# Moving the RWKV gate projection behind the recurrence, and one weight split behind the norm's scaling

### What does this kernel compute?

```python
g = jax.nn.sigmoid(gl) @ g2
...
mean = jnp.mean(y, axis=-1, keepdims=True)
var = jnp.mean(jnp.square(y - mean), axis=-1, keepdims=True)
y = (y - mean) * lax.rsqrt(var + RW_GN_EPS)
y = y * ph(ln_w) + ph(ln_b)
y = y + jnp.sum(r * k * r_k.astype(F32), axis=-1, keepdims=True) * v
return (y.reshape(b, s, RW_WIDTH) * g).astype(proj.dtype)
...
h = h + mix                  # mix = concat([o_a, o_b]) @ w_out
h = h + conv_glu(rmsnorm_2(h, ffn_norm[i]), ...)
```

### What does the change do?

The gate projection leaves the recurrence: all eight slots now hold output rows of groups 2 and 3, and the gate's matmuls come right after the recurrence into banks 2 and 3. The copy of the gate by ScalarE is gone; VectorE applies scale, norm weight, norm bias and bonus in four products per half, and multiplies by the gate straight from PSUM. Behind the variance sums TensorE now has four output rows, where it had seven. Apart from this, the split of chunk `co + 7` (the fourth of the FFN) moves on both engines from ahead of the norm's root and scaling to the start of the FFN's first pair, on VectorE ahead of `scale_early`.

```diff
@@ ScalarE
                 def pair(q, par, cu, cg, first=False, second=False):
+                    if not first or f == 2:
+                        split_hi(cu.ahead())
                     if not first:
-                        split_hi(cu.ahead())
                         gate(q - 1, 1 - par)
...
-            for b in range(2):
-                act.wait_ge(g_proj, b + 1)
-                nc.scalar.activation(slot[4][:, 2 * b:2 * b + 2, :],
-                                     ps[:, 3, :].rearrange("p (b t) -> p b t", b=2), ACT.Copy).then_inc(g_out, 1)
             act.wait_ge(ch_y, 1)
...
             split_hi(Chunk(co + 3).ahead())
-            split_hi(Chunk(co + 4).ahead())
             root_norm(N_FF2)
@@ VectorE
                 def pair(q, par, cu, cg, first=False):
+                    if not first or f == 2:
+                        split_lo(cu.ahead())
                     if first:
                         for i in range(2):
                             scale_early(n, i, c0 + i, i)
-                    else:
-                        split_lo(cu.ahead())
...
-                if 1 <= c < 3:
-                    dve.wait_ge(g_out, c)
-                    for k in (2 * c - 2, 2 * c - 1):
-                        nc.vector.scalar_tensor_tensor(out=slot[9][:, k, :], in0=slot[9][:, k, :], scalar=col("rw_lnb", k),
-                                                       in1=slot[4][:, k, :], op0=ALU.add, op1=ALU.mult).then_inc(bonus_made, 1)
...
-            dve.wait_ge(yc_made, 2)
-            for k in range(RBLK):
-                own.mark(nc.vector.scalar_tensor_tensor(out=slot[15][:, k, :], in0=slot[12][:, k, :],
-                                                        scalar=col("rw_lnw", k), in1=slot[4][:, k, :], op0=ALU.mult,
-                                                        op1=ALU.mult))
-            dve.wait_ge(bonus_made, 6)
             for b in range(2):
+                dve.wait_ge(y_rstd, b + 1)
+                for k in (2 * b, 2 * b + 1):
+                    own.mark(nc.vector.scalar_tensor_tensor(out=slot[15][:, k, :], in0=slot[12][:, k, :],
+                                                            scalar=col("rw_lnw", k), in1=slot[14][:, k, :], op0=ALU.mult,
+                                                            op1=ALU.mult))
                 own.wait()
-                dve.wait_ge(y_rstd, b + 1)
-                y = slot[15][:, 2 * b:2 * b + 2, :]
-                link(nc.vector.tensor_tensor(y, y, slot[14][:, 2 * b:2 * b + 2, :], ALU.mult))
-                nc.vector.tensor_tensor(y, y, slot[9][:, 2 * b:2 * b + 2, :], ALU.add).then_inc(ro_made, 1)
+                for k in (2 * b, 2 * b + 1):
+                    own.mark(nc.vector.scalar_tensor_tensor(out=slot[15][:, k, :], in0=slot[15][:, k, :],
+                                                            scalar=col("rw_lnb", k), in1=slot[9][:, k, :], op0=ALU.add,
+                                                            op1=ALU.add))
+                own.wait()
+                dve.wait_ge(g_proj, b + 1)
+                nc.vector.tensor_tensor(slot[15][:, 2 * b:2 * b + 2, :], slot[15][:, 2 * b:2 * b + 2, :],
+                                        ps[:, 2 + b, :].rearrange("p (b t) -> p b t", b=2), ALU.mult).then_inc(ro_made, 1)
...
             split_lo(Chunk(co + 3).ahead())
-            split_lo(Chunk(co + 4).ahead())
             root(N_FF2)
@@ TensorE
+            fill = [(g, k) for g in (2, 3) for k in range(4)]
...
-                if c < 2:
-                    gate_rows(2 * c)
-                else:
-                    out_rows(2, 2 * c - 4)
+                out_rows(*fill[2 * c])
...
-                if c < 2:
-                    gate_rows(2 * c + 1)
-                else:
-                    out_rows(2, 2 * c - 3)
+                out_rows(*fill[2 * c + 1])
...
             last.then_inc(ch_y, 1)
-            out_rows(3, 0)
-            out_rows(3, 1)
+            for b in range(RBLK):
+                for k in range(2):
+                    last = plain(half(2 + b // 2, b % 2), lora_w[:, 2 + k, P * b:P * b + P], gl[:, k, :], k == 0, k == 1)
+                if b % 2:
+                    last.then_inc(g_proj, 1)
             head_sums(0, 12, h_mean, y_mean, lambda b: pe.wait_ge(y_made, b // 2 + 1) if b % 2 == 0 else None)
-            out_rows(3, 2)
-            out_rows(3, 3)
-            out_rows(0, 0)
+            for k in range(4):
+                out_rows(0, k)
             head_sums(0, 13, h_mean, y_var, lambda b: pe.wait_ge(y_sq, b // 2 + 1) if b % 2 == 0 else None)
-            for k in range(1, 4):
-                out_rows(0, k)
             for k in range(4):
                 out_rows(1, k)
```

More of the change, by code:

```diff
@@ L303, in build @@
             sem(n) for n in ("ch_x", "ch_xs", "ch_u", "ch_us", "ch_s", "ch_st", "ch_y")]
-        y_made, y_mean, yc_made, y_sq, y_var, y_rstd, g_proj, g_out, ro_made, ro_hi, ro_lo = [
-            sem(n) for n in ("y_made", "y_mean", "yc_made", "y_sq", "y_var", "y_rstd", "g_proj", "g_out", "ro_made", "ro_hi",
+        y_made, y_mean, yc_made, y_sq, y_var, y_rstd, g_proj, ro_made, ro_hi, ro_lo = [
+            sem(n) for n in ("y_made", "y_mean", "yc_made", "y_sq", "y_var", "y_rstd", "g_proj", "ro_made", "ro_hi",
                              "ro_lo")]
```

### Where does the old version spend its time?

The page is one execution under the profiler, slowest core; times in us unless marked ns, Lnnn a source line. Parts: engine busy times, 40 slices in busy tenths (PEclk is TensorE's granted clock), DMA queues, the critical chain, the costliest instruction groups (busy, mean ns, idle before and its releaser), DMA issues.

```text
span 1326.5 us, 29295 instructions
## 1 busy us (share of the span) xinstructions
PE 1301.6 (98%) x12212; PEld 1269.2 (96%) x12212; DVE 914.5 (69%) x1296; ACT 756.9 (57%) x981; POOL 44.1 (3%) x37
## 2 busy tenths in 40 slices
PE   9999999999999999999999999999999999999997
PEld 8999999998999999999989899999999889999997
DVE  4779776488479876468746377666488879666556
ACT  6657665367657665357554266554376776554444
POOL 1010000010010000010000010000001001000000
PEclk9999999999999999999999999999999999999999
DMA  8455554545345555535401136553634335555520
GB/s 332 176 206 191 190 190 190 190 191 193 126 159 191 190 190 190 190 122 191 160 34 45 57 135 223 190 187 133 230 131 183 124 127 207 191 190 190 190 96 32
DMA packets 31980, 220.61 MB, mean 166 GB/s; under 512 B 3712, under 2 KB 3840, under 8 KB 6160
## 3 DMA queue, kind: packets, MB, share of 16 engines
q1 hardware_dynamic: 30672, 213.36, 44.3%
q0 software_dynamic: 784, 4.85, 1.1%
q10 hardware_dynamic: 432, 1.05, 0.2%
HBM read 218.20 MB, written 1.05 MB: 165 GB/s over the span
## 4 chain that ended last, share of the span: by engine, by line
PE 85%; DVE 9%; ACT 4%; issue 1%; DMA 1%; POOL 0%; SPq 0%; DVEq 0%; ACTq 0%; POOLq 0%
PE ps L1845 21%; PE ps L1846 21%; PE ps L1847 21%; PE ps L1856 17%; DVE w_lo L1104 3%; PE ps L1851 2%; PE ps L1852 1%; PE ps L1853 1%; ACT w_hi L504 1%; DVE xt L1156 1%; PE ps L2067 1%; DMA raw<-stream 1%; DVE xA L1166 1%; DVE xB L1166 0%; DVE xB L1128 0%
## 5 line engine op out<-in xcount | busy, mean ns | idle before, releaser
L1104 DVE TENSOR_TENSOR w_lo<-raw,w_hi 128x2048 fp32r<-128x2048 f32 x197 | 449.5, 2287 | 147.1 <-ACT w_hi L504 146.7
L504 ACT ACTIVATE w_hi<-raw 128x2048 fp32r<-128x2048 f32 x197 | 375.9, 1913 | 171.1 <-PE ps L1847 165.1
L1845 PE MATMUL ps<-xB,w_hi 128*128 128x256 f32 x1120 | 314.3, 281 | 1.7 <-DVE up_acc L1230 1.7
L1846 PE MATMUL ps<-xB,w_hi 128*128 128x256 f32 x1120 | 312.8, 279 | 0.0
L1847 PE MATMUL ps<-xB,w_lo 128*128 128x256 f32 x1120 | 312.7, 279 | 0.0
L1845 PEld LDWEIGHTS ps<-xB,w_hi 128*128 128x128 f32 x1120 | 210.5, 188 | 3.2 <-DVE up_acc L1230 1.9
L1845 PE MATMUL ps<-xA,w_hi 128*128 128x256 f32 x744 | 211.0, 284 | 1.6 <-ACT ml_v L1020 1.1
L1846 PEld LDWEIGHTS ps<-xB,w_hi 128*128 128x128 f32 x1120 | 210.5, 188 | 0.1
L1847 PEld LDWEIGHTS ps<-xB,w_lo 128*128 128x128 f32 x1120 | 210.5, 188 | 0.0
L1846 PE MATMUL ps<-xA,w_hi 128*128 128x256 f32 x744 | 207.7, 279 | 0.0
L1847 PE MATMUL ps<-xA,w_lo 128*128 128x256 f32 x744 | 207.6, 279 | 0.0
(11 more groups left out here) (287 smaller groups left out, 1869.3 us busy)
## 6 DMA issues: line engine op xcount, KB each, us to landing
raw<-stream SPq DMA_DIRECT2D x199, 1024.0 KB, 4.8
raw<-stream SPq DMA_DIRECT2D x4, 512.0 KB, 7.8
at_bias<-rel POOLq DMA_DIRECT2D x1, 2048.0 KB, 8.3
hT<-x_t SPq DMA_DIRECT2D x4, 256.0 KB, 7.0
lora_w<-lora POOLq DMA_DIRECT2D x1, 1024.0 KB, 5.1
out_t<-xt SPq DMA_DIRECT2D x4, 256.0 KB, 2.4
hcon<-hyc POOLq DMA_DIRECT2D x1, 576.0 KB, 4.1
wsT<-wst ACTq DMA_DIRECT2D x1, 512.0 KB, 4.3
```

Of the source, the lines that this page charges most:

```text
L504: nc.scalar.activation(w_hi[c.slot][:], raw[c.slot][:], ACT.Copy).then_inc(hi_made, 1)
L1104: nc.vector.tensor_tensor(w_lo[c.slot][:], raw[c.slot][:], w_hi[c.slot][:].bitcast(F32), ALU.subtract).then_inc(lo_made, 1)
L1845: nc.tensor.matmul(out, wh, xh, start=start, stop=False, skip_group_check=True)
L1846: nc.tensor.matmul(out, wh, xl, start=False, stop=False, skip_group_check=True)
```

### How fast was the old version?

| what | value |
| --- | --- |
| time, median of 3 | 1327.05 us (1325.68 to 1328.3) |
| the profiled execution's own time | 1328.3 us |
| its span in the trace | 1326.5 us |
| busy: TensorE, VectorE, ScalarE | 98%, 69%, 57% |
| share of the chain that ended last: TensorE, VectorE, ScalarE | 85%, 9%, 4% |
| one fp32r matmul 128x256, start to start | 0.117 us (six make an output row: 0.70 us) |
| an output row in a slot of the recurrence (743.51 to 744.41 us) | 0.90 us |
| end of the recurrence on TensorE; start of the rows k = 4 | 753.62 us; 765.4 us |
| ScalarE: Exp of half a group norm; table load; rounding of a chunk | 0.63; 1.28; 1.92 us |
| VectorE: the rest of a chunk; the sum of rounded halves, 128x512 | 2.29; 0.69 us |
| first chunk of the FFN's second pair starts; its second chunk | 789.7 us; 795.2 us |

### Faster or slower?

Change in run time: +0.51%.

The changed kernel takes 1334.51 us (1332.87 to 1335.72), the kernel before in the same session 1328.2 us (1325.68 to 1328.98): ratio 1.0051, 95% interval 1.0039 to 1.0063. The medians, of five executions of each kernel, differ by 6.3 us; the ratio stands for 6.8 us, its interval for 5.2 to 8.4 us. All fifteen executions of the changed kernel on record lie between 1332.87 and 1337.26 us, with a median of 1334.04 us.

The account below looks back on a forecast made before the run. The prediction took TensorE (98% busy) to bound the kernel: group norm and gate +4.3 us less 0.6 us, weight splits +1.3 us, in sum +5.0 us, giving 1332.0 us, between 1329.5 and 1334.0 us.

Parts of the forecast that it names:

- TensorE bounds the kernel, and what it waits is lost: Whole kernel: TensorE is 98% busy, so its waits decide and nothing downstream has slack to absorb the loss.
- Output rows in all slots end the recurrence 0.6 us sooner: Recurrence: row slots take 0.90 us where gate slots take 1.06 us, so it ends about 0.6 us sooner.
- The gate's matmuls lengthen the serial chain: Group norm after the recurrence: operand at about 16.1 us, filler out at 12.7 us, stall 3.4 us; +4.3 us.
- The stall costs its own length, and TensorE is busy throughout behind it: Behind the group norm's stall: 3.4 us of stall counted at its length, with TensorE busy throughout.
- The moved weight split costs 1.3 us, as the earlier scaling buys nothing: FFN's start: scaling starts 2.2 us sooner without use; first product ends about 1.3 us later, TensorE's wait lengthens: +1.3 us.
- The sum: Whole kernel: +3.7 us from group norm and gate, +1.3 us from weight splits, +5.0 us together, 1332.0 us.
- The rival, no slowdown to speak of: Recurrence: freed of gate copies and four VectorE products, worth up to 2.4 us; earlier scaling cancels split loss; 1328.5 us, chance 0.08.

### Why was the prediction wrong: the stall's size was right, the clock behind it was left out?

The main cause of the measured +6.3 us is the order of TensorE's work behind the recurrence. The gate's eight matmuls stand ahead of the mean sums, on the serial path, and filler is missing behind the variance sums; TensorE stalls 3.36 us there, and its clock then runs at half for some 5 us of work, which costs 2.4 us more. With the gate's matmuls moved behind the variance sums, and all else of the gate part kept, the loss fell from 0.55% (interval 0.40 to 0.71) to 0.15% (0.06 to 0.24). The moved weight split adds 1.2 us in the trace.

Point by point:

- *TensorE bounds the kernel, and what it waits is lost.* Right. With the gate part alone (both weight splits put back in their old place), TensorE was 6.1 us later at the FFN's first matmul, counted from the start of the recurrence (52.69 us, before 46.63 us), and the kernel 7.5 us slower.
- *Output rows in all slots end the recurrence 0.6 us sooner.* Right in size: 22.22 us instead of 22.87 us in the run with the gate part alone. The trace of the full change shows 22.73 us, as TensorE there stood 0.54 us for no releaser that the profile names.
- *The gate's matmuls lengthen the serial chain: the finished operand is there 16.1 us after the recurrence, and TensorE, out of filler, stalls 3.4 us; +4.3 us.* Right, in mechanism and size: 16.0 us, 3.36 us of stall, +4.17 us. (The terms as forecast add up to 10.3 us at VectorE's first product and not to 10.4 us; the trace has 10.4 us. The rows k = 4 of the kernel before start at 765.58 us and not at 765.4 us, which moves the sum by under 0.2 us.) The chain was Ln and Exp behind a first variance sum about 2.7 us later, and VectorE's 2.45 us per half.
- *The stall costs its own length, and TensorE is busy throughout behind it.* This step failed, by omission: the sum priced the stall at its length and had no term for the clock, so that what follows was taken to run at the full pace of 0.117 us per matmul. The granted clock fell to 0.50 about 1.3 us before the end of the stall, and the matmuls behind it, 24 of them, started 0.21 us apart: 24 times 0.096 us is 2.3 us, and the stretch from the rows k = 4 to the FFN took 14.44 us instead of 11.91 us. With 12 unused matmuls in the stall the clock stayed at 1.00, and the same start of the FFN came 2.4 us sooner; the loss of the gate part fell from 0.55% (0.40 to 0.71) to 0.30% (0.20 to 0.40).
- *The moved weight split costs 1.3 us, as the earlier scaling buys nothing.* As lost time up to the product it was right: 1.19 us in the trace of the full change. The price by itself was mis-sized, in part for the same reason: with the split alone moved the kernel was 3.1 us slower (ratio 1.0021, 1.0011 to 1.0031). TensorE's wait of 1.7 us had become two of 0.70 and 1.88 us, 8 us apart, and behind them the clock stood at half for about 3.5 us in the profiled execution, which costs 1.5 us. Another 1.1 us went in matmuls that start 117.8 instead of 116.7 ns apart, of which the cause stays open.
- *The sum: +5.0 us, 1332.0 us, at most 1334.0 us.* Measured: +6.3 us, 1334.51 us. Of the 2.5 us between, 1.15 us is the starting point: the forecast counted from 1327.05 us, and beside the changed kernel the kernel before took 1328.2 us. That part is the difference between two sets of executions of the same kernel and says nothing of the change. The rest is the loss itself. In the traces the changed kernel loses 7.7 us from the start of the recurrence on: the forecast 5.0 us, 2.5 us in the stretch at half clock, and 0.2 us of small terms. The kernel before had lost 1.0 us net ahead of the recurrence, by a half clock of its own that the other trace lacks, so the spans differ by 6.7 us. Single executions of one kernel differ by about 3 us, so the medians do not tell 6.3 from 6.7 us.
- *The rival, no slowdown to speak of: the gate copies and VectorE's products in the recurrence had held it back.* Wrong: in the trace of the kernel before, TensorE has no wait over 0.4 us within the recurrence. Without them the recurrence gained 0.65 us, which the shorter filler explains (four slots of 0.90 us instead of 1.06 us).

What stays open. The two parts do not add up: the gate part alone was at 1.0055, the split part alone at 1.0021, the full change at 1.0051. The intervals of the gate part alone and of the full change (1.0040 to 1.0071, 1.0039 to 1.0063) leave room for the 1.2 us of the waits but hardly for 3.1 us. With the gate's matmuls behind the variance sums, or with unused matmuls in the stall, the moved split cost 0.31% and 0.24% (1.0046 against 1.0015, 1.0054 against 1.0030). A half-clock stretch behind the stall may spare the kernel a second one 30 us later. That is not shown: the trace of the full change has a clock of 1.00 from 794 to 812 us, but one trace doesn't speak for all executions, and with the gate's matmuls behind the variance sums and the split moved the clock stayed full behind the same waits (0.70 and 1.88 us) with no stall ahead.

### What carries over to other kernels?

Price a stall of TensorE as its length plus what the matmuls behind it lose if the clock falls to half; here 3.4 us of stall cost another 2.4 us, and two waits of 2.6 us together another 1.5 us in some executions. Work of TensorE that a serial chain needs only at its end is better placed behind the chain's last matmul, where the engine would wait, than ahead of its first. A transfer of preparation from an engine with slack to a later place gains nothing where no one waited for what it made way for, and it can split one wait into two.

### What did the runs show of the hardware?

- Half-clock stretches come behind waits that in other executions of the same code pass at full clock. At about 580 us, in code that the change does not touch, waits of 1.32 and 0.71 us were followed by half clock in the trace of the kernel before, and waits of 1.32 and 0.72 us by full clock in that of the changed kernel. Windows of the kernel before:

```profile
580.00:582.00 2.00, 1.29 (x8) 1.22 (x8) 2.00 (x4) 2.00 (x6) 1.33 (x1) 0.77 0.00 0
582.00:584.00 2.00, 2.00 (x11) 2.00 (x11) 2.00 (x3) 2.00 (x4) 1.55 (x2) 0.50 0.00 0
```

  The same windows of the changed kernel:

```profile
580.00:582.00 2.00, 1.28 (x11) 1.08 (x11) 2.00 (x7) 2.00 (x6) 0.70 (x1) 1.00 0.02 8
582.00:584.00 2.00, 2.00 (x20) 2.00 (x19) 2.00 (x2) 2.00 (x6) 1.86 (x2) 1.00 0.00 0
```

  So like waits can cost their length alone or about 1.5 us more. At the end of the FFN's up and gate products a wait of 1.83 us passed at full clock in the trace of the kernel before, and one of 1.88 us was followed by about 3.4 us at half in that of the kernel with the gate's matmuls behind the variance sums and the splits put back. This chance is likely a part of the spread of 3 us between executions of one kernel; how large a part is not shown. (The page "TensorE: Matmul & The Clock Gate" of the Trainium skill, Part 1, says that the monitor runs freely and is not reset by a kernel's start; that would fit, and no run here shows it.)
- The same loop of matmuls at a granted clock of 1.00 had two paces: 116.7 ns from start to start in the traces before and after, 117.8 ns in those of the kernels with the gate part alone and with the weight split alone moved. Over the thousand or so matmuls of the FFN's first two thirds that makes 1.1 us, and no row of the profile names a cause.
